# A routed-experts layer on one core: tile 0's router in the mixer's last tile, the last output product behind it

**Profiler page.** How to read it: one execution, slowest core, us unless ns; L and a number is a source line. 1 busy time by engine, 2 the same in 40 slices (tenths; PEclk the granted TensorE clock), 3 DMA queues, 4 the chain that set the end, 5 groups by cost and what they waited for, 6 DMA issues and landing times.

```text
span 3874.3 us, 41767 instructions
## 1 busy us (share of the span) xinstructions
PE 3323.5 (86%) x11689; PEld 1833.6 (47%) x11689; DVE 2319.2 (60%) x4938; ACT 1389.8 (36%) x3804; POOL 1416.6 (37%) x1241
## 2 busy tenths in 40 slices
PE   6989999799995988888797798889879779888876
PEld 5978677355554533443353253344335325434432
DVE  4642511366645776577468557747856865775685
ACT  3331011144432443434433433343433344434333
POOL 1211311000001446444444545544444444454444
PEclk9999999899997999999999999999899999999999
DMA  4264621423316999999999999999999999999997
GB/s 168 89 234 169 233 96 45 169 88 98 97 60 264 425 422 427 416 427 426 399 427 422 403 426 422 427 401 426 420 402 427 423 411 416 421 427 408 426 424 334
DMA packets 211936, 1263.34 MB, mean 326 GB/s; under 512 B 26618, under 2 KB 51842, under 8 KB 75460
## 3 DMA queue, kind: packets, MB, share of 16 engines
q0 software_dynamic: 159824, 1114.89, 69.1%
q1 hardware_dynamic: 51844, 145.43, 10.8%
HBM read 1211.88 MB, written 48.35 MB: 325 GB/s over the span
## 4 chain that ended last, share of the span: by engine, by line
DMA 26%; PE 25%; DVE 7%; issue 6%; ACT 2%; POOL 2%; POOLq 0%; DVEq 0%; SPq 0%; ACTq 0%
DMA e_buf<-in_experts,e_idx 26%; PE ps L1995 20%; PE ps L1687 4%; DVE e_buf L2062 2%; POOL e_buf L1942 2%; ACT e_diag L2036 1%; DVE r_pos L1735 1%; DVE r_work L1740 1%; ACT e_wts L2034 1%; DVE r_iu L1735 0%; PE ps L2012 0%; DVE r_row L1770 0%; DVE r_work L1769 0%; ACT e_acts L2033 0%; DVE r_top L1731 0%
## 5 line engine op out<-in xcount | busy, mean ns | idle before, releaser
L1995 PE MATMUL ps<-e_buf,e_diag 128*128 128x512 f32 x4096 | 1945.7, 623 | 419.2 <-ACT e_diag L2036 340.1
L1942 POOL DMA_INDIRECT e_buf<-in_experts,e_idx x1024 | 1268.1, 1238 | 1261.7 <-PE ps L1995 1022.3
L2062 DVE SCALAR_TENSOR_TENSOR e_buf<-e_buf,e_h 128x1024 f32<-128x1024 f32 x1024 | 1240.7, 1225 | 790.7 <-DMA e_buf<-in_experts,e_idx 775.3
L1995 PEld LDWEIGHTS ps<-e_buf,e_diag 128*128 128x128 f32 x4096 | 773.6, 198 | 1515.1 <-issue 765.3
L2033 ACT ACTIVATE e_acts<-e_dots 128x1 f32<-128x1 f32 x1024 | 207.2, 202 | 1440.9 <-DVE e_buf L2062 1439.4
L2036 ACT ACTIVATE e_diag<-ident,e_wts 128x128 f32<-128x128 f32 x1024 | 411.1, 401 | 35.1
L2034 ACT ACTIVATE e_wts<-e_acts,e_gate 128x1 f32<-128x1 f32 x1024 | 301.5, 294 | 34.1 <-ACT e_acts L2033 1.0
L1687 PEld LDWEIGHTS ps<-r_h2T,r_wq 128*128 128x128 f32 x2304 | 269.6, 193 | 34.6 <-issue 34.6
L1687 PE MATMUL ps<-r_h2T,r_wq 128*128 128x128 f32 x2304 | 270.1, 276 | 3.1 <-DMA r_wq<-in_w_query 3.1
L1251 PE MATMUL ps<-xo_w_out,xo_catT 128*128 128x512 f32 (+1 forms) x576 | 254.8, 597 | 9.0 <-DMA xo_w_out<-in_w_out 7.4
L75 PE MATMUL ps<-p_wth,hT_high 128*128 128x512 f32 (+1 forms) x432 | 173.3, 401 | 0.3 <-PEq L483 0.3
(11 more groups left out here) (328 smaller groups left out, 2788.7 us busy)
## 6 DMA issues: line engine op xcount, KB each, us to landing
p_wt<-in_w_mod SPq DMA_DIRECT2D x8, 2048.0 KB, 9.5
e_buf<-in_experts,e_idx POOLq DMA_INDIRECT x1024, 13.1
p_wt<-in_w_rows SPq DMA_DIRECT2D x6, 2048.0 KB, 9.1
proj_d<-p_ev POOLq DMA_DIRECT2D x48, 256.0 KB, 2.3
x_zgv<-proj_d SPq DMA_DIRECT2D x8, 1536.0 KB, 6.3
p_w<-in_w_chan SPq DMA_DIRECT2D x20, 512.0 KB, 4.4
m_w<-in_w_mod SPq DMA_DIRECT2D x4, 2048.0 KB, 11.1
r_wq<-in_w_query SPq DMA_DIRECT2D x4, 2048.0 KB, 8.2
```

Source lines behind the costliest of these rows:

```text
L1942: return pool.indirect_dma_start(out=buf[s][:], out_offset=None, in_=io["experts"], in_offset=bass.IndirectOffsetOnAxis(ap=numbers, axis=0 ...
L1995: last = nc.tensor.matmul(g.bank(cols), diag[:, k % RING, :], buf[k % RING][:, D + cols * 512:D + (cols + 1) * 512], start=(k == 0), stop= ...
L2062: V.scalar_tensor_tensor(out=down, in0=down, scalar=1.0, in1=row, op0=ALU.mult, op1=ALU.mult, accum_out=out).then_inc(sem, 1)
```

**Starting point.**

- median of three runs: 3877.71 us (3876.33 to 3880.38)
- the profiled execution: 3875.74 us
- its span: 3874.3 us
- TensorE busy: 3323.5 us, 86%
- VectorE busy: 2319.2 us, 60%
- ScalarE busy: 1389.8 us, 36%
- gathers: 1114.89 MB, 69.1% of the 16 DMA engines' time
- chain that ended last: gathers 26% of the span, the experts' products 20%

**Task.**

```python
mod = (jax.nn.silu(c) @ w_mod[l] + b_mod[l]).reshape(-1, N_MOD, 1, D_MODEL)
sh1, sc1, g1, sh2, sc2, g2 = (mod[:, i] for i in range(N_MOD))
h = rmsnorm(x, norm_mix[l]) * (1 + sc1) + sh1
y, cb, sb, gb = mixer(h, ...)               # ends in concatenate([y, o]) @ w_out
x = x + g1 * y
h = rmsnorm(x, norm_ffn[l]) * (1 + sc2) + sh2
x = x + g2 * peer(h, w_query[l], sub_keys1[l], sub_keys2[l], expert_down[l], expert_up[l])

def block_fn(xb):                            # peer, per row; 8 heads, 128 keys a side, top 16
    qd = (xb @ w_query).astype(f32).reshape(-1, PEER_HEADS, 2, PEER_DQ // 2)
    s1 = jnp.einsum('thd,hkd->thk', qd[:, :, 0], sub_keys1.astype(f32))
    s2 = jnp.einsum('thd,hkd->thk', qd[:, :, 1], sub_keys2.astype(f32))
    v1, i1 = lax.top_k(s1, PEER_TOPK)
    v2, i2 = lax.top_k(s2, PEER_TOPK)
    n = xb.shape[0]
    cand = (v1[..., :, None] + v2[..., None, :]).reshape(n, PEER_HEADS, PEER_TOPK * PEER_TOPK)
    cand_idx = (i1[..., :, None] * PEER_NKEYS + i2[..., None, :]).reshape(n, PEER_HEADS, PEER_TOPK * PEER_TOPK)
    top_s, pos = lax.top_k(cand, PEER_TOPK)
    idx = jnp.take_along_axis(cand_idx, pos, axis=-1)
    g = jax.nn.softmax(top_s, axis=-1)
    u = expert_down[idx]
    act = jax.nn.gelu(jnp.einsum('thkd,td->thk', u, xb).astype(f32), approximate=False)
    return jnp.einsum('thk,thkd->td', (g * act).astype(xb.dtype), expert_up[idx])
```

**Change tried.** Memory that both last phases use is allotted once, in a class `Kept`, with a pad ahead of it; the experts' ring lies in the tile of the output weights, and the four query blocks in tiles of the mixer. In the mixer, the h2 of tile 0, two blocks of query weights and the keys are loaded once the last tile no longer needs the room, and TensorE turns h2 and computes the first query block and half of the second. The last output product, its residual, norm and stores move into the experts' phase, behind the first two blocks' key scores. Query blocks 2 and 3 are loaded there and computed within tile 0. In the entry the first block of modulation weights is loaded ahead of the prompt rows, and the modulation products of the projections are placed otherwise by one place.

```diff
             sp.dma_start(ncols[:], io["norm_cols"]).then_inc(cols_in, 16)
+            sp.dma_start(w[0][:], io["w_mod"][0]).then_inc(w_in[0], 16)
             for t in range(NT):
                 sp.dma_start(x[:, t, :], io["x_prompt"][t * P:(t + 1) * P, :]).then_inc(x_in[t], 16)
-            for n in range(2):
-                sp.dma_start(w[n][:], io["w_mod"][n]).then_inc(w_in[n], 16)
+            sp.dma_start(w[1][:], io["w_mod"][1]).then_inc(w_in[1], 16)
...
-            keep_part(0)
+                if n == 1:
+                    keep_part(0)
...
+                if n == 0:
+                    pe.wait_ge(picks, 6)
+                    turned_parts(0)
                 if n == 2:
                     partial(1)
-                if n == 3:
-                    pe.wait_ge(picks, 6)
-                    turned_parts(0)
                 if n == 6:
...
-        late_at = lambda J: EARLY + (J - 35) // 2 if J >= 35 and J % 2 and J <= 51 else None
+        late_at = lambda J: EARLY + (J - 37) // 2 if J >= 37 and J % 2 and J <= 53 else None
...
-                    for n in {13: (5, 6), 14: (7,), 15: (8, 9), 16: (10,), 17: (11,)}.get(c, ()):
+                    for n in {13: (5,), 14: (6,), 15: (7, 8), 16: (9,), 17: (10, 11)}.get(c, ()):
...
+class Kept:
+
+
+    def __init__(self, g, st):
+        sb = lambda n, s: st.enter_context(g.nc.sbuf_tensor("k_" + n, s, F32))
+        flat = lambda ap: ap.rearrange("p a b -> p (a b)")
+        sb("pad", [P, 88])
+        self.w_out, rows = sb("w_out", [P, 2 * KD, D]), sb("rows", [P, 11, D])
+        wide, wide1 = sb("wide", [P, 4 * D]), sb("wide1", [P, 4 * D])
+        xs, chan = sb("xs", [P, D]), sb("chan", [P, (NXBC + NQK) * P])
+        self.zgv = wide1[:, 0:3 * D].rearrange("p (a c) -> p a c", c=D)
+        self.yb = wide1[:, 3 * D:4 * D].rearrange("p (h c) -> p h c", c=HP)
+        self.h2T = sb("h2T", [P, KD, P])
+        self.cat, self.catT = flat(rows[:, 0:2, :]), flat(rows[:, 2:4, :]).rearrange("p (k r) -> p k r", r=P)
+        self.x, self.x1, self.h2, self.junk, self.gate1, self.scale2, self.shift2 = (rows[:, 4 + n, :] for n in range(7))
+        self.dec = wide[:, 0:2 * D].rearrange("p (h t) -> p h t", t=P)
+        self.xdt, self.xend = (wide[:, (2 + n) * D:(3 + n) * D].rearrange("p (h c) -> p h c", c=HP) for n in range(2))
+        self.xs = xs[:].rearrange("p (h c) -> p h c", c=HP)
+        self.xbc = chan[:, 0:NXBC * P].rearrange("p (c t) -> p c t", t=P)
+        self.qk = chan[:, NXBC * P:(NXBC + NQK) * P].rearrange("p (c t) -> p c t", t=P)
+        self.buf = [flat(self.w_out[:, 2 * s:2 * s + 2, :]) for s in range(RING)]
+        query = lambda ap: ap.rearrange("p (k c) -> p k c", c=512)
+        self.wq1 = query(wide1[:])
+        self.wq0, self.wq2, self.wq3 = query(wide[:]), query(flat(rows[:, 0:4, :])), query(flat(rows[:, 4:8, :]))
+        self.router_h2, self.keys = xs[:], chan[:, 0:2 * PH * P].rearrange("p (u c) -> p u c", c=P)
+        self.fin_x1, self.fin_gate2, self.fin_y = (rows[:, 8 + n, :] for n in range(3))
...
+            sp.wait_ge(y_ps, NT)
+            sp.wait_ge(su_ps, NT)
+            sp.dma_start(kept.wq0, io["w_query"][0]).then_inc(pre_wq, 16)
+            sp.wait_ge(gprod, NT)
+            sp.dma_start(kept.keys, io["sub_keys"]).then_inc(pre_keys, 16)
+            sp.wait_ge(y_used, NT)
+            sp.wait_ge(out.h2_stored, 32)
+            sp.dma_start(kept.router_h2, g.h2_d[0:P, :]).then_inc(pre_h2, 16)
+            sp.wait_ge(out.cat_ready, NT)
+            sp.wait_ge(gs_ps, NT)
+            sp.dma_start(kept.wq1, io["w_query"][1]).then_inc(pre_wq1, 16)
             load_x(NT - 1)
...
-            with pool.Fori(0, NT) as n:
+            with pool.Fori(0, NT - 1) as n:
                 out.store(pool, n + 1, n * P, P)
-            pool.wait_ge(out.x1_stored, 16 * (NT + 1))
-            pool.wait_ge(out.h2_stored, 16 * (NT + 1))
+            pool.wait_ge(out.x1_stored, 16 * NT)
...
-            out.product(pe, NT, range(0, 2 * KD), False, P)
+            pe.wait_ge(pre_h2, 16)
+            pe.wait_ge(gs_ready, NT + 1)
+            turn_h2(g, kept.router_h2).then_inc(pre_T, 1)
+            pe.wait_ge(pre_wq, 16)
+            pe.wait_ge(out.catT_kept, 2 * (NT + 1))
+            pe.wait_ge(pre_kept, 1)
+            for m in range(4):
+                query_product(g, kept.wq0, kept.h2T, 0, m)
+            pe.wait_ge(pre_wq1, 16)
+            for m in range(2):
+                query_product(g, kept.wq1, kept.h2T, 1, m)
...
-            for n in (NT - 1, NT):
-                out.norm2(act, n, P)
+            act.wait_ge(pre_T, 1)
+            keep_h2T(g, kept.h2T).then_inc(pre_kept, 1)
...
-            out.residual(dve, NT, False, P)
-            out.modulate(dve, NT, False, P)
...
+def turn_h2(g, h2):
+    for k in range(KD):
+        last = g.nc.tensor.transpose(g.ps[:, 2 * 512 + k * P:2 * 512 + (k + 1) * P], h2[:, k * P:(k + 1) * P], g.ident[:])
+    return last
+
+
+def keep_h2T(g, h2T):
+    return g.nc.scalar.activation(h2T[:].rearrange("p k r -> p (k r)"), g.ps[:, 2 * 512:4 * 512], ACT.Copy)
+
+
+def query_product(g, wq, h2T, b, m):
+    for k in range(KD):
+        last = g.nc.tensor.matmul(g.bank(4 + b, cols=P, at=m * P), wq[:, k, m * P:(m + 1) * P], h2T[:, k, :],
+                                  start=(k == 0), stop=(k == KD - 1))
+    return last
 
...
+    def tensor_first(self, pe):
+
+
+        g = self.g
+        pe.sem_inc(self.h2T_ps, 1)
+        pe.sem_inc(self.q_ps, 1)
+        self.tensor_scores(pe, 0, 0)
+        yield
+        for b in (1, 2, 3):
+            if b != 1:
+                pe.wait_ge(self.wq_in[b], 16)
+            for m in range(2 if b == 1 else 0, 4):
+                last = query_product(g, self.wq[b], self.h2T, b, m)
+                if m == 3:
+                    last.then_inc(self.q_ps, 1)
+                if m % 2:
+                    yield
+            self.tensor_scores(pe, 0, b)
+            yield
 
...
+    def scalar_first(self, act):
+        act.sem_inc(self.h2T_kept, 1)
+        for b in range(2):
+            self.scalar_query(act, 0, b)
+            yield
+            self.scalar_scores(act, 0, b)
+            yield
+        self.scalar_exp(act, 0, 0)
+        yield
+        for b in (2, 3):
+            self.scalar_query(act, 0, b)
+            yield
+            self.scalar_scores(act, 0, b)
+            yield
+        self.scalar_exp(act, 0, 1)
+        yield
+
     def scalar(self, act, n):
...
-FIRST_ACT_PIECES = {6: 1}
-FIRST_DVE_PIECES = {0: 4, 1: 4, 2: 4, 3: 4, 4: 3, 5: 3, 7: 1}
+OWN_PE_PIECES = {1: 1, 2: 1, 4: 1, 5: 1, 6: 1, 8: 1}
+OWN_ACT_PIECES = {3: 1, 5: 1, 7: 1, 9: 1, 14: 1}
+OWN_DVE_PIECES = {6: 3, 7: 2, 10: 4, 11: 4, 12: 5, 13: 4, 15: 1}
+NEXT_PE_PIECES = {q: 1 for q in range(9, 22)}
+NEXT_ACT_PIECES = {q: 1 for q in (10, 12, 14, 15, 17, 18, 20, 21, 22, 23, 30)}
+NEXT_DVE_PIECES = {16: 3, 17: 2, 18: 3, 19: 3, 20: 4, 21: 4, 22: 3, 24: 4, 25: 4, 26: 4, 27: 4, 28: 4, 29: 3, 31: 1}
...
-            sp.dma_start(rt.h2[:], g.h2_d[0:P, :]).then_inc(rt.h2_in, 16)
-            rt.load_constants(sp)
+            sp.sem_inc(rt.h2_in, 16)
+            sp.wait_ge(l_prod, RING)
+            rt.load_weights(sp, 2)
+            sp.wait_ge(l_x1, 1)
+            sp.dma_start(g.x1_d[SEQ - P:SEQ, :], x1).then_inc(l_stored, 16)
+            sp.wait_ge(l_h2, 1)
+            sp.dma_start(g.h2_d[SEQ - P:SEQ, :], last_h2).then_inc(l_stored, 16)
+            sp.wait_ge(l_stored, 32)
+            rt.load_weights(sp, 3)
...
+                    if k < RING:
+                        wait_apart(pool, l_prod, k + 1)
+                    for part, (at, ready, count, ks) in enumerate(((0, rt.first_numbered, 1, slice(0, 32)),
+                                                                   (32 - RING, rt.numbered, 1, slice(32, 64)),
+                                                                   (60, rt.numbered, 2, slice(64, 128)))):
                         if k == at:
                             wait_apart(pool, ready, count)
                             nc.gpsimd.tensor_copy(idx[:, ks], rt.idx[:, ks]).then_inc(first_kept, 1)
...
-            drive(rt.tensor(pe, 0), 99)
+            own = rt.tensor_first(pe)
+            drive(own, 3)
+            for s in range(RING):
+                for k in (2 * s, 2 * s + 1):
+                    for cols in range(2):
+                        last = nc.tensor.matmul(g.bank(2 + cols), kept.catT[:, k, :], kept.w_out[:, k, cols * 512:(cols + 1) * 512],
+                                                start=(k == 0), stop=(k == 2 * KD - 1))
...
-                        drive(route, PE_PIECES.get(k // GROUP, 0))
+                        if first:
+                            drive(own, OWN_PE_PIECES.get(k // GROUP, 0))
+                            if k // GROUP == 8:
+                                pe.wait_ge(l_gated, 1)
...
+            def norm_last():
+                act.wait_ge(l_x1, 1)
+                chain = Chain(act, l_ach)
```

(110 more changed lines are left out.)

56 lines of the change are left out of this document (26 added, 30 removed).

**Effect.** The kernel now needs 1.2% less time.

| | before | after |
|---|---|---|
| median | 3879.05 us (4 runs, 3876.33 to 3881.41) | 3830.47 us (4 runs, 3828.11 to 3837.49) |
| ratio to before | 1 | 0.9881 (0.9869 to 0.9893) |
| profiled execution, its span | 3875.74, 3874.3 us | 3831.13, 3829.7 us |
| TensorE, VectorE busy | 3323.5, 2319.2 us | 3323.0, 2319.1 us |

A forecast was written before the change was run, and what follows sets the result against it. The prediction took the DMA engines to set the time from the first gather on, TensorE and VectorE in turn before it. Sum: 48.7 - 14.8 - 8 + 2 = 28 us gained, so 3850 us, range 3828 to 3865.

The forecast's parts named there:

- the main mechanism: Change of phase: tile 0 is projected from about 1136 us, the output product hides behind VectorE's search, gathers start 48.7 us earlier.
- starts the gathers 48.7 us earlier: Start of the experts' phase: first gathers go at 1171 us, against 1219.8 us before.
- 1154.5 us by the prediction: Start of the experts' phase: key scores at 1154.5 us, after the new phase begins at 1152; before, 1203.29 us.
- 3.46 us by the prediction: Output product behind the search: frees a buffer each 3.46 us, delaying gathers 5 to 8 little.
- 14.8 us for 6.3 MB of traffic: DMA-bound stretch: two query blocks, last tile's x1 and h2, two constant rows move in; 14.8 us lost at 427 GB/s.
- 8 us, an estimate: Tile 0: last tile's norm, VectorE work and the search's second half squeeze the ring; 8 us lost.
- 2 us to loading the first modulation weights ahead of x: Entry: the first modulation product no longer follows all rows of x; 2 us gained.
- no change of the rate: Experts' phase: no change of the steady rate from the ring's address; no gain counted.
- the ring's address: Gather buffers in the experts' phase: their new address was expected to leave the steady rate unchanged.
- The way to a loss: Tile 0: delayed search starves the ring throughout, VectorE falls behind; 40 us more, ending at 3890 us; chance of slower 0.04.

**Why the prediction was right, and where its terms were off.**

The prediction said 3850 us (3828 to 3865), 28 us gained; the kernel takes 3830.5 us, 48.6 us gained. Way and range held, and so did the main mechanism; the likeliest value was 20 us too high, and the measured time lies near the fast end of the range. The main cause of the gain is that the last output product, 27.7 us of TensorE, now runs behind the search for tile 0 instead of ahead of it, so that the gathers of expert rows, which set the time from there on, begin earlier: with the product alone put back ahead of the search the kernel took 3864.9 us.

**The main cause, confirmed.** Ahead of those gathers the kernel before had TensorE alone for 27.7 us on the last output product, then a barrier, a load and the first queries, while the DMA engines had little to do. The prediction said that moving tile 0's router in front and the product behind it starts the gathers 48.7 us earlier relative to the mixer's end. The traces have 54.25 us (numbers at 1165.53 instead of 1219.78 us), 5.54 us of them from the phases before: 48.7 us. The steps on the way fit too: with those 5.54 us added back, the first key scores reached VectorE at 1154.8 us, against 1154.5 us by the prediction. The product freed a gather buffer each 3.43 us, against 3.46 us by the prediction. With the product alone put back ahead of the key scores, the first scores reached VectorE 27.9 us later and the kernel took 3864.9 us instead of 3830.5 us. So the hidden product is 27.9 of the 48.7 us of early start, and the largest part of the gain. The rest has no run of its own. By the rows, the stretch from the mixer's last tile to the last store of h2 ahead of the barrier shrank from 37.6 to 7.5 us, as the product and the last tile's residual and norm are out of it, and the one from that store to the first key scores, with the barrier in it, from 28.5 to 10.0 us, as the load and the first queries are out of it.

**What tile 0 gives back, size right, but not to be had back by parts.** The prediction took off 14.8 us for 6.3 MB of traffic moved into a stretch bound by DMA and 8 us, an estimate, for the ring of gather buffers starved by late work, 22.8 us together; tile 0, the first 128 tokens, took 20.0 us longer. The DMA engines' own account splits it nearly so: 6.0 MB more in tile 0, 14.2 us at 427 GB/s, their full rate in these traces, and 5.8 us more below that rate, for which one new hole of 6.0 us stands, in which GpSimd waited for the expert numbers of the tile's second half. That the 8 us came near 5.8 us is luck in part, as no row gave them. And each part alone is worth less than its price. Without 4.2 MB of the loads (9.8 us at 427 GB/s) tile 0 was 4.0 us shorter: 4.1 us of them had run while the ring was full and the DMA engines would have been idle. With 4.6 of the 6.0 us of the hole closed it was 2.7 us shorter, since a wait of 4.84 us for buffers that TensorE frees stood right behind. Neither made the kernel's time differ from 3830 us by more than its interval, and two profiles of tile 0 with the same loads and waits differ by 2.9 us, so that only "less than the price" is shown for the first, and no size for the second.

**The first phases, mis-sized.** The prediction gave 2 us to loading the first modulation weights ahead of x, and nothing, without a reason, to the shifted modulation products in the projections. These edits alone, on the old kernel, were worth 8.7 us (ratio 0.9977, 0.9968 to 0.9986). The entry shows 1.6 us of it: TensorE's first product of the projections begins at 52.22 instead of 53.85 us. The other 7 us come behind it; which of the shifted products earns them wasn't isolated.

**The steady tiles, missed.** The prediction expected no change of the rate. Tiles 1 to 7 gained 9.8 us in the two profiles, 1.4 us a tile from store to store. It was right that the ring's address does nothing in the old kernel: moved by 256 bytes, to a multiple of 512, it left 3878.0 against 3878.6 us and 325.5 us a tile. In the new kernel the address of the old one gave 3835.9 us, which four runs can't tell from 3830.5 us. But the gain is not all scatter either: three profiles with the old experts' phase have 325.5, 325.5 and 325.7 us a tile, five with the new one 324.1, 325.1, 324.7, 324.8 and 324.2. The ranges don't overlap, and the means are 1.0 us apart. From the start of tile 1 to the last sum the means are 2289.8 and 2283.6 us, so about 6 of the 9.8 us hold in the mean. What in the new phase does it, new places of the other tiles or another order of instructions, wasn't isolated and stays open. The 325.1 us are those of the new kernel with the old ring address, so an effect of the address there isn't excluded.

**The 20.7 us that were missing.** The first phases were worth 6.7 us more than the prediction gave them, tile 0 gave back 2.8 us less, and the steady tiles gained about 6 us (9.8 us in the one pair of profiles). These make 15.5 to 19.3 us. The rest is about the interval of the measured ratio, 4.7 us either way, and is put down to nothing.

**The way to a loss** was that the delayed search starves the ring over all of tile 0 and costs 40 us more. The starving was there, but it was 6.0 us.

**What to carry to other kernels.**

Where a phase bound by DMA follows one bound by an engine, look for what the first transfer waits for: a microsecond saved ahead of it was paid out in full here (27.9 us of start made 29 to 34 us of time), while 9.8 us of traffic inside the bound stretch were worth 4.0 us to it and nothing that the kernel's time shows, as a full ring or the next wait stood behind them. Work that the first transfer doesn't need, such as a last output product, goes behind the work that it does need. And a reordering early in the kernel that looks like bookkeeping deserves a term of its own in the sum.

**What was not expected of the hardware.**

Six kernels with the same code of the first two phases, five of them with the same mixer too, were profiled once each, and the mixer's last tile ended up to 8 us apart in them (the store of the SSD state at 1131.72, 1131.51, 1130.76, 1127.12, 1124.72 and 1123.66 us; the one at 1124.72 has the old mixer). In one pair TensorE's granted clock between 260 and 280 us was 0.83 in the one, with 5 us at 0.50, the level of 1.2 GHz, behind a stretch in which TensorE was busy for 0.71 of 4 us, and 1.00 in the other. That explains a part of the scatter at most. The spread of 8.1 us is nearly what the edit of these phases is worth, 8.7 us: one pair of profiles showed it as 5.5 us, another as 12.5 us, and the 11 timed runs of the edit alone were what gave its size.
